# A hybrid decoder layer on one core: projection blocks interleaved with the HGRN2 levels, the gate sums moved, two turned blocks in two PSUM banks

**Profiler page.** The page is one execution under the profiler, slowest core; times in us unless marked ns, Lnnn a source line. Parts: engine busy times, 40 slices in busy tenths (PEclk is TensorE's granted clock), DMA queues, the critical chain, the costliest instruction groups (busy, mean ns, idle before and its releaser), DMA issues.

```text
span 1238.7 us, 15497 instructions
## 1 busy us (share of the span) xinstructions
PE 1044.2 (84%) x6100; PEld 546.7 (44%) x6100; DVE 453.2 (37%) x810; ACT 209.3 (17%) x388; POOL 123.8 (10%) x138
## 2 busy tenths in 40 slices
PE   3798999999999974777888999983689999999910
PEld 1685345454554433563455545542333333333300
DVE  5363111601102109966867332226111222222137
ACT  5200000020001320344464210110000000000002
POOL 1001100000000020201000021120100000000045
PEclk9798999999999995586999999995689999999965
DMA  9626730110110000007000000002977739647665
GB/s 387 238 69 203 205 120 1 51 52 1 51 52 0 1 1 3 2 2 309 32 1 1 1 34 34 35 28 67 423 307 261 295 122 363 243 164 283 225 227 214
DMA packets 47071, 158.11 MB, mean 128 GB/s; under 512 B 3178, under 2 KB 27770, under 8 KB 41507
## 3 DMA queue, kind: packets, MB, share of 16 engines
q1 hardware_dynamic: 32864, 98.09, 21.1%
q10 hardware_dynamic: 6628, 33.24, 7.0%
q0 software_dynamic: 7520, 25.95, 6.3%
HBM read 227.26 MB, written 21.23 MB: 201 GB/s over the span
## 4 chain that ended last, share of the span: by engine, by line
PE 77%; DVE 12%; issue 3%; DMA 3%; POOL 2%; ACT 2%; ACTq 0%; POOLq 0%; SPq 0%; DVEq 0%
PE psum L1362 17%; PE psum L1713 13%; PE psum L1643 9%; PE psum L1700 7%; PE psum L1358 7%; PE psum L1356 3%; PE psum L1572 2%; PE psum L1590 2%; PE psum L1688 2%; POOL region_a L514 2%; DMA region_d<-in_gate_up 2%; PE psum L1662 1%; PE psum L1324 1%; PE psum L1605 1%; PE psum L1576 1%
## 5 line engine op out<-in xcount | busy, mean ns | idle before, releaser
L1362 PE MATMUL psum<-region_b,region_c 128*128 128x512 f32 x480 | 209.5, 596 | 0.0
L1362 PEld LDWEIGHTS psum<-region_b,region_c 128*128 128x128 f32 x480 | 91.1, 191 | 113.4 <-issue 113.0
L1713 PE MATMUL psum<-region_d,region_c 128*64 128x512 f32 x384 | 87.5, 609 | 5.2 <-DMA region_d<-in_gate_up 5.2
L1713 PE MATMUL psum<-region_a,region_c 128*64 128x512 f32 x384 | 86.7, 604 | 2.3 <-ACT region_c L717 2.3
L1643 PE MATMUL psum<-region_c,region_d 128*128 128x512 f32 x192 | 86.8, 595 | 0.0
L1358 PE MATMUL psum<-region_c,region_b 128*128 128x384 f32 (+1 forms) x256 | 83.6, 489 | 0.0
L1236 DVE TENSOR_TENSOR region_d<-region_d,psum 128x256 f32<-128x256 f32 x24 | 10.1, 421 | 162.2 <-ACT region_d L727 162.2
L1358 PEld LDWEIGHTS psum<-region_c,region_b 128*128 128x128 f32 x256 | 48.5, 190 | 34.2 <-issue 0.2
L1230 DVE TENSOR_TENSOR region_c<-psum,region_e 128x1024 f32<-128x1024 f32 x24 | 29.4, 1225 | 71.4 <-PE psum L1700 71.4
L1643 PEld LDWEIGHTS psum<-region_c,region_d 128*128 128x128 f32 x192 | 35.9, 190 | 42.7 <-issue 42.7
L1713 PEld LDWEIGHTS psum<-region_d,region_c 128*64 128x64 f32 x384 | 27.3, 140 | 56.9 <-issue 56.9
(11 more groups left out here) (347 smaller groups left out, 1337.4 us busy)
## 6 DMA issues: line engine op xcount, KB each, us to landing
region_a<-in_gate_up SPq DMA_DIRECT2D x24, 2048.0 KB
region_d<-in_gate_up SPq DMA_DIRECT2D x24, 2048.0 KB
region_a<-in_down ACTq DMA_DIRECT2D x24, 1024.0 KB
region_d<-in_down ACTq DMA_DIRECT2D x24, 1024.0 KB
region_d<-in_ada_w SPq DMA_DIRECT2D x16, 1024.0 KB, 7.3
y_d<-region_c ACTq DMA_DIRECT2D x24, 512.0 KB, 2.8
region_c<-in_w_in SPq DMA_DIRECT2D x6, 1536.0 KB, 7.2
region_d<-in_x SPq DMA_DIRECT2D x4, 1024.0 KB, 10.4
```

The source lines that it names most:

```text
L1362: mm = pe.matmul(bank(u % WIN_BANKS), ring[:, k, m * P:(m + 1) * P], hT[:, k, 512 * h:512 * h + 512], start=(k == 0), stop=(k == KD - 1))
L1713: mm = pe.matmul(bank(j % 2)[SUB * c:SUB * c + SUB], rowT[j % 2][:, k, SUB * c:SUB * c + SUB], wgu[2 * (j % 2) + c][:, k], start=(k == 0), ...
```

**Starting point.**

| what | value |
|---|---|
| median of 3 runs | 1237.96 us (1235.47 to 1238.0) |
| the profiled execution's own time, and its span | 1240.57 us, 1238.7 us |
| PE (TensorE) busy | 1044.2 us, 84% |
| DVE (VectorE) busy | 453.2 us, 37% |
| ACT (ScalarE) busy | 209.3 us, 17% |
| POOL (GpSimd) busy | 123.8 us, 10% |
| chain that ended last | PE 77%, DVE 12%, issue 3%, DMA 3%, POOL 2%, ACT 2% |

**Reference program.**

```python
D_MODEL, SEQ, DEPTH, BATCH = 1024, 1024, 1, 1
FOX_HEADS, FOX_HEAD_DIM, Q_BLOCK = 6, 64, 128
HGRN_HEADS, HGRN_KEY_DIM, HGRN_VAL_DIM = 6, 64, 64

def fox_attention(q, k, v, log_f):
    cum = cumsum(log_f, axis=1)                  # the gate sums
    for blk in range(seq // Q_BLOCK):            # 128 queries at a time
        lo, hi = blk * Q_BLOCK, (blk + 1) * Q_BLOCK
        logits = einsum('bhqd,bhkd->bhqk', q[lo:hi], k[:hi]) * scale
        logits = logits + cum[lo:hi, None] - cum[None, :hi]
        outs.append(softmax(where(causal, logits, -inf)) @ v[:hi])

def _hgrn2_chunk(state, chunk):
    q, k, v, log_f = chunk
    b = cumsum(log_f, axis=2)
    decay = exp(where(causal, b[t] - b[s], -inf))   # per key channel
    scores = einsum('bhtd,bhsd,bhtsd->bhts', q, k, decay)
    o = scores @ v + (q * exp(b)) @ state
    new_state = exp(b_last) * state + (k * exp(b_last - b)).T @ v

def reference(...):
    h = rms_norm(x, norm_mix_w) * (1 + sc_m) + sh_m
    z = h @ w_in                                  # 1024 x 2950, all projections
    fq, fk, fv, ff, su, hq, hf, hi, hg = split(z)
    o_fox  = rms_norm(fox_attention(fq, fk, fv, log_sigmoid(ff + bias)))
    o_s5   = rms_norm(s5_mixer(su, ...))
    o_hgrn = hgrn2_mixer(hq, hf, hi, hg, ...)     # per head RMS norm, silu(hg)
    x = x + g_m * (concatenate([o_fox, o_s5, o_hgrn]) @ w_out)
    x = x + g_f * moe_ffn(rms_norm(x) * (1 + sc_f) + sh_f)   # 16 experts, 2 per token
    return rms_norm(x, final_norm_w)
```

**Patch.** It puts the last six projection blocks and the levels into one sequence: block 0, the turning of the gates, block 1, then level 0, and a further block before each of the levels 1 to 4. VectorE takes the gates' sums between its copies of blocks 0 and 1; the gates' logarithm moves on ScalarE into the evictions of `fq`, and the wait of VectorE for it ahead of the level loop moves with it. For this the zero-padded queries `qz`, the score blocks `s_blk` and the sums lie elsewhere, the levels use the PSUM banks 4 to 7 instead of 0 to 3, and the memset of the score tiles stays behind the last block. In the attention's first 12 pairs both heads' turned probabilities lie side by side in banks 4 and 5, TensorE turns both before any values product, and ScalarE copies the second head's. VectorE lays `pick16` out ahead of its last HGRN2 multiplications, and the first logits wait for fewer results.

```diff
 lmask = sb("lmask", len(NARROW) * BLK // 2, I32)
-idle16 = sb("idle16", 512, BF16)
+decay16 = sb("decay16", T, BF16)
 ident, ones = cst[:, C_ID:C_ID + P], cst[:, C_ONE:C_ONE + P]
...
 fq, fk = cut(ra, 0, HG_M, T), cut(ra, 3072, HG_M, T)
-decay16 = ra[:, 7680:8192].bitcast(BF16)
...
-qz = [cut(rc, 0, 2, T), cut(rb, 0, 2, T), cut(rb, 2048, 2, T)]
-s_blk = cut(rb, 4096, len(HG_U), 4, 2 * BLK).rearrange("p u n (g t) -> p u n g t", g=2)
...
+qz = [cut(ra, 6144 + 2048 * m, 2, T) for m in range(HG_M)]
+s_blk = cut(rc, 0, len(HG_U), 4, 2 * BLK).rearrange("p u n (g t) -> p u n g t", g=2)
 sT = [cut(rc, 2048 + 1024 * u, 4, 2 * P).rearrange("p n (g t) -> p n g t", g=2) for u in range(len(HG_U))]
...
 cHg = cut(rd, 3072, HG_M, T)
-cum, cum_rest = ra[0:FOX_H, 8192:8192 + T], ra[0:FOX_H, 9216:9216 + T]
-cum16 = ra[0:FOX_H, 10240:10752].bitcast(BF16)
-HB_T, HB_S, HB_O = [4, 5, 6, 7, 4, 5], [0, 1, 2], [6, 7, 3, 4, 5, 0]
+cum, cum_rest = rc[0:FOX_H, 1536:1536 + T], rc[0:FOX_H, 2560:2560 + T]
+cum16 = rc[0:FOX_H, 3584:4096].bitcast(BF16)
+HB_T, HB_S, HB_O = [0, 1, 2, 3, 0, 1], [4, 5, 6], [7, 2, 3, 0, 1, 4]
...
     pool.wait_ge(sem("decay_zero"), 1)
-    pool.wait_ge(sem("win_mm"), unit_range("fq")[-1] + 1)
     for m in range(HG_M):
-        if m == 1:
-            pool.wait_ge(sem("win_mm"), len(UNITS))
         for g in range(2):
...
             pool.wait_ge(sem("hg_laid"), 2 * m + g + 1)
+    pool.wait_ge(sem("win_mm"), len(UNITS))
+    pool.wait_ge(step("cum_done"), nth("cum_done"))
     pool.memset(rc[:, 2048:8192], 0.0).then_inc(sem("hg_laid"), 1)
...
-    def take(name, out_of):
-        for u in unit_range(name):
+    def take(name, out_of, part=slice(None)):
+        for u in unit_range(name)[part]:
             g, where = UNITS[u]
...
     act.activation(s5_gate.rearrange("p s n -> p (s n)"), bank(4, 4), ACT.Sigmoid).then_inc(step("s5_gate"), 1)
-    take("fq", lambda w, b: [(fq[:, w[0], 512 * w[1]:512 * w[1] + 512], b, ACT.Copy, FOX_D ** -0.5)])
+    fq_out = lambda w, b: [(fq[:, w[0], 512 * w[1]:512 * w[1] + 512], b, ACT.Copy, FOX_D ** -0.5)]
+    take("fq", fq_out, slice(0, 1))
+    act.wait_ge(sem("flog"), 1)
+    for c, (f, src, sc, bias) in enumerate(((ACT.Abs, flog, 1.0, 0.0), (ACT.Exp, fln, -1.0, 0.0), (ACT.Ln, fln, 1.0, 1.0))):
+        act.activation(fln, src, f, scale=sc, bias=bias).then_inc(sem("fln"), 1)
+        act.wait_ge(sem("fln"), c + 1)
+    take("fq", fq_out, slice(1, None))
...
-    act.wait_ge(sem("flog"), 1)
-    for c, (f, src, sc, bias) in enumerate(((ACT.Abs, flog, 1.0, 0.0), (ACT.Exp, fln, -1.0, 0.0), (ACT.Ln, fln, 1.0, 1.0))):
-        act.activation(fln, src, f, scale=sc, bias=bias).then_inc(sem("fln"), 1)
-        act.wait_ge(sem("fln"), c + 1)
...
             last = act.copy(sT[u][a:a + BLK, :, :, a + BLK:a + 2 * BLK],
-                            bank(u % 4)[a:a + BLK, 0:256].rearrange("p (n g t) -> p n g t", n=4, g=2))
+                            bank(4 + u % 4)[a:a + BLK, 0:256].rearrange("p (n g t) -> p n g t", n=4, g=2))
         last.then_inc(sem("wide_taken"), 1)
...
         act.wait_ge(sem("hg_mm"), 7 * 6 + u + 1)
-        act.copy(sT[u][0:64, :, :, 64:P], bank((6 + u) % 4)[0:64].rearrange("p (n g t) -> p n g t", n=4, g=2)).then_inc(sem("wide_taken"), 1)
+        act.copy(sT[u][0:64, :, :, 64:P], bank(4 + (6 + u) % 4)[0:64].rearrange("p (n g t) -> p n g t", n=4, g=2)).then_inc(sem("wide_taken"), 1)
         spread(u, 1)
...
         i = pairs[p][0]
-        if i < 4:
+        if i < 4 and g == 0:
             return
...
             act.wait_ge(sem("f_pv"), p - 1)
+        if i < 4:
+            act.copy(probT[p % 2][g][:, 0:i + 1], bank(5)[:, 0:(i + 1) * P].rearrange("p (k q) -> p k q", q=P)).then_inc(sem("fT_act"), 1)
+            return
         act.copy(probT[p % 2][g][:, 4:i + 1], bank(5)[:, 0:(i - 3) * P].rearrange("p (k q) -> p k q", q=P)).then_inc(sem("fT_act"), 1)
...
-    def take(name, out_of):
-        for u in unit_range(name):
+    def take(name, out_of, part=slice(None)):
+        for u in unit_range(name)[part]:
             g, where = UNITS[u]
...
     dve.tensor_tensor(s5_y, s5_y, b3(srstd, S5_W), ALU.mult).then_inc(step("s5_o"), 1)
+    dve.wait_ge(sem("fln"), 3)
+    dve.scalar_tensor_tensor(out=flog, in0=flog, scalar=0.0, in1=fln, op0=ALU.min, op1=ALU.subtract).then_inc(sem("flog"), 1)
     dve.wait_ge(step("s5_o_tr"), nth("s5_o_tr"))
...
-    take("fk", lambda w, b: [(fk[:, w[0], 512 * w[1]:512 * w[1] + 512], b)])
...
-    dve.wait_ge(sem("fln"), 3)
-    dve.scalar_tensor_tensor(out=flog, in0=flog, scalar=0.0, in1=fln, op0=ALU.min, op1=ALU.subtract).then_inc(sem("flog"), 1)
     dve.wait_ge(sem("mask_in"), 16)
...
     dve.tensor_copy(neg16[:], cst[:, C_NEG:C_NEG + P]).then_inc(sem("mask16"), 1)
-    dve.memset(idle16[:], 0.0).then_inc(sem("mask16"), 1)
...
+    fk_out = lambda w, b: [(fk[:, w[0], 512 * w[1]:512 * w[1] + 512], b)]
+    take("fk", fk_out, slice(0, 1))
+    cumulated()
+    take("fk", fk_out, slice(1, 2))
     for k in range(8):
+        if 1 <= k <= 4:
+            take("fk", fk_out, slice(k + 1, k + 2))
         for u, (m, r) in enumerate(HG_U):
             dve.wait_ge(sem("hg_mm"), 6 * k + u + 1)
-            b = bank((6 * k + u) % 4)
+            b = bank(4 + (6 * k + u) % 4)
             if k == 0:
...
             grown(k, 5)
-        if k == 6:
-            cumulated()
     dve.wait_ge(sem("hf_grown"), 7 * 6)
...
         dve.tensor_tensor(cHg[:, m, rs], bank(HB_O[u]), hgate[:, m, rs], ALU.mult).then_inc(sem("hg_gated"), 1)
+    dve.wait_ge(sem("hg_gated"), len(HG_U))
+    dve.tensor_copy(pick16[0:96], cst[0:96, C_DIAG:C_DIAG + FOX_H].unsqueeze(2).to_broadcast([96, FOX_H, P])).then_inc(sem("mask16"), 1)
     for u, (m, r) in enumerate(HG_U):
...
-    dve.wait_ge(sem("hg_gated"), len(HG_U))
-    dve.tensor_copy(pick16[0:96], cst[0:96, C_DIAG:C_DIAG + FOX_H].unsqueeze(2).to_broadcast([96, FOX_H, P])).then_inc(sem("mask16"), 1)
...
         p, g = u // 2, u % 2
+        if p < 12 and g == 1:
+            return
         dve.wait_ge(sem("f_T"), u + 1)
...
-    def project(name):
-        for u in unit_range(name):
+    def project(name, part=slice(None)):
+        for u in unit_range(name)[part]:
             g, where = UNITS[u]
...
     mm.then_inc(step("s5_o_tr"), 1)
-    project("fk")
...
                     q = qz[m][:, :, ts]
-                    o = bank(s % 4)[b, w * n:w * n + w]
+                    o = bank(4 + s % 4)[b, w * n:w * n + w]
                     if k == 0:
...
                     t0 = 512 * r + P * n + a
-                    mm = pe.matmul(bank(s % 4)[a:a + x, 2 * x * n:2 * x * n + 2 * x].rearrange("p (g t) -> p g t", g=2),
+                    mm = pe.matmul(bank(4 + s % 4)[a:a + x, 2 * x * n:2 * x * n + 2 * x].rearrange("p (g t) -> p g t", g=2),
                                    hk[:, m, t0:t0 + x], qz[m][:, :, t0 + x:t0 + 2 * x], start=True, stop=True)
...
         pe.wait_ge(sem("keT_ready"), 6)
-        if HB_O[u] == 0:
+        if HB_O[u] == 4:
             pe.wait_ge(sem("hg_S"), 1)
...
-    pe.wait_ge(sem("ev_dve"), evacuated("dve", len(UNITS) - 1))
-    pe.wait_ge(sem("ev_act"), evacuated("act", len(UNITS) - 1))
+    project("fk", slice(0, 1))
     pe.wait_ge(sem("s5_done"), 4)
-    for k in range(6):
-        narrow_scores(k)
-    wide_scores(6, 32)
     pe.wait_ge(sem("flog"), 2)
...
     mm.then_inc(step("f_tr"), 1)
+    project("fk", slice(1, 2))
+    pe.wait_ge(step("cum_done"), nth("cum_done"))
+    narrow_scores(0)
+    for k in range(1, 5):
+        project("fk", slice(k + 1, k + 2))
+        narrow_scores(k)
+    pe.wait_ge(sem("ev_dve"), evacuated("dve", len(UNITS) - 1))
+    pe.wait_ge(sem("ev_act"), evacuated("act", len(UNITS) - 1))
+    narrow_scores(5)
+    wide_scores(6, 32)
     wide_scores(7, 64)
-    pe.wait_ge(step("cum_done"), nth("cum_done"))
     for u in range(4):
...
-    pe.wait_ge(sem("hg_powers"), 12)
-    pe.wait_ge(sem("mask16"), 4)
+    pe.wait_ge(sem("hg_powers"), 10)
+    pe.wait_ge(sem("mask16"), 3)
...
+    def copied(n):
+        small, large = min(n, 24), max(n - 24, 0)
+        return (small + 1) // 2 + large, small // 2 + large
...
+    def wait_copied(n):
+        if n:
+            a, b = copied(n)
+            pe.wait_ge(sem("fT_dve"), a)
+            if b:
+                pe.wait_ge(sem("fT_act"), b)
...
         pe.wait_ge(sem("f_norm"), u + 1)
-        if u >= 1:
-            pe.wait_ge(sem("fT_dve"), u)
-            before = sum(pairs[v // 2][0] >= 4 for v in range(u))
-            if before:
-                pe.wait_ge(sem("fT_act"), before)
+        if p >= 12:
+            wait_copied(u)
+        elif g == 0:
+            wait_copied(2 * p)
+        o = 2048 + (512 * g if p < 12 else 0)
         for kb in range(pairs[p][0] + 1):
-            mm = pe.transpose(psum[:, 2048 + kb * P:2048 + (kb + 1) * P], prob[p % 2][g][:, kb * P:(kb + 1) * P], ident)
+            mm = pe.transpose(psum[:, o + kb * P:o + (kb + 1) * P], prob[p % 2][g][:, kb * P:(kb + 1) * P], ident)
```

(17 more changed lines are left out.)

**After the run.** Change in run time: -3.5%.

The changed kernel takes 1194.36 us (median of 4 runs, 1192.23 to 1195.35) against 1237.98 us for the kernel before (4 runs, 1235.47 to 1240.79): 43.6 us less, a ratio of 0.9645 with a 95% interval of 0.962 to 0.967. The forecast was 1200 us, 38 us less.

What follows compares the result with a forecast made beforehand. The prediction took the six fk blocks as bound by PE and the levels by DVE. Its terms, 28 + 6.5 + 2 + 3 - 1.5 = 38 us saved, gave 1200 us, with a range of 1191 to 1215 us.

Steps and rivals of the forecast that it cites:

- The main cause: Projection blocks and levels: overlapping them starts level 0 on DVE at about 431, 35 us earlier; most of four blocks hides.
- The price of a block between two levels: Levels with blocks between: each block costs DVE about 1 us waiting and a 0.7 us copy, 7 us for four.
- The wait for the logarithm: Ahead of level 0: DVE starts at 465.9 after waiting for ACT's logarithm; no size of its own was given.
- The end of level 5: Levels: after the cost of the moved blocks, level 5 ends 28 us earlier.
- The sums of the gates: Behind level 6: the sums, 7.3 us before, move under block 1, saving 6.5 us; ACT's copies may hold back a little.
- The front of the attention: Ahead of the attention: DVE has one operation less behind its last multiplications, about 1 to 2 us, summed as 2.
- The short pairs: Attention's short pairs: ACT takes half of the copies, which should save some 3 us.
- Memsets beside VectorE: Memsets that now run beside DVE: a loss of 1 or 2 us, summed as 1.5.
- The clock: Interleaved levels: if it fell, blocks take 13.7 us, four cost 28 us more, time about 1240 us; expected to hold.

**Why the prediction was right, and where its terms missed.**

- **The main cause: the last projection blocks and the HGRN2 levels run at the same time.** The forecast was that the six blocks were bound by TensorE, the levels by VectorE, and that four of the blocks would fit into VectorE's time. It held. With all six blocks put back ahead of the levels, and everything else as changed, the kernel took 1212.3 us against 1194.4: 18.0 us of the 43.6 are the overlap. The other parts that were tried one at a time gave 8.7 us (the logarithm, put alone into the kernel before), 5.7 (the gates' sums) and 7.7 (the turned blocks), both taken out of the changed kernel; the four make 40.1 us, which leaves 3.5 for the front of the attention and for chance, as far as such parts can be added. In the interleaved stretch of 41.10 us TensorE was busy for 37.42 and VectorE for 37.09, where before a stretch of 41.00 us in the levels had VectorE busy throughout and TensorE for 20.48.
- **The price of a block between two levels** was put at 7 us for four: a wait of about 1 us and a copy of 0.7 each. VectorE waited 0.9, 0, 1.95 and 1.1 us for them, 4.0 in all, and each copy took 0.69; the levels 0 to 5 took 7.0 us longer than before. When TensorE was through with the levels 0 to 3, VectorE had 6.2, 7.1, 5.2 and 6.0 us of them left, where the forecast had 6 each time, and the block that followed took 7.1. The longest wait follows a gap of 1.44 us on TensorE inside a level, which the profile puts down to no other engine; without it the price would have been lower.
- **The wait for the logarithm** was counted in the forecast inside the earlier start of level 0, not by itself. It is a large part: with the logarithm alone moved in the kernel before, it took 1229.45 us instead of 1238.15, and level 0 began right behind the last block. VectorE had waited 9.8 us: ScalarE's two table loads and three short activations took 3.4 us, but stood in its queue behind eight copies of 5.1 us together, and these behind GpSimd's zeroing of the queries, which began after the last block.
- **The end of level 5 was to come 28 us earlier**; measured from VectorE's copy of the S5 results ahead of the first block, it came 28.8 us earlier.
- **The sums of the gates** were to give 6.5 us. Between the ends of level 5 and level 7 the trace shows 7.4 us less, their full length. With them put back behind level 6 the kernel took 1200.0 us, only 5.7 us more. The sums then cost 7.4 us behind level 6 and 1.1 more behind level 7, but at the front 2.3 us are saved: in the changed kernel they end 1.3 us after block 1, and the turning of the gates (0.9 us) stands between two blocks. The forecast let the sums run under block 1 and counted nothing for them there. That its 6.5 us lies within 1 us of the measured 5.7 is luck: too little behind level 6, and nothing at the front.
- **The front of the attention** was put at 2 us and gave 3.4: 27.6 us from the end of level 7 to the first maxima before, 24.3 after. The layout of `pick16` in front of the last multiplications and the early first logits are about 2 us of it (a cast of 0.55 us and a wait of 1.52 us are gone from the place); most of the rest lies in the state products and comes with the sums: with the sums put back behind level 6, and the attention as changed, it was 25.4 us. The layout and the early logits were not tried alone.
- **The short pairs** (the attention's first 12 pairs of a query block and a pair of heads) were the term most mis-sized: 3 us were forecast. With the turned blocks handled as before the kernel took 1202.0 us, 7.7 us more; the trace before to after shows 5.5 us. At the full clock a pair of three blocks took 3.5 us with one PSUM place and one copying engine and 2.4 to 3.0 us with two. In the forecast only the copies that ScalarE takes over were counted; that TensorE no longer stops between the two heads' transposes (0.5 us in such a pair) was not. The low clock was shorter too, by estimates from the mean clock some 13 us of the first 37 after, 18 of 42 before and 23 of 45 in the run with the old handling; its part was not separated, nor that of the PSUM place from that of the copying engine and the order.
- **Memsets beside VectorE** were put at 1 to 2 us of loss. The memset of the score tiles (5.23 us, from 470.12) ran beside level 4, and there the operations kept their times: 0.68 us for the 128x512 product, 0.42 us for the 128x256 one, as without it. The zeroing of the queries (5.96 us, from 417.27) ran beside the sums, and one operation of theirs took 1.44 us instead of 0.68. That is 0.8 of the 1.33 us for which level 0 waited, and all that the traces show of this term: the loss came, at half the size, and through the sums and not in the levels.
- **The clock** was named as the way to the other side: at the low level a block would take 13.7 us and the time would be about 1240 us (28 us for four blocks, and some 12 for a slower start of the attention, for which the forecast gave no reason). It held at 1.00 from 428.9 to 470, with TensorE at nine tenths busy, and the blocks took 7.1 us each. Where the levels stand alone, with the blocks ahead of them, it was 0.50 and TensorE busy 19.93 of 38 us. The level loop needed about 52 us either way: 52.0 and 52.1 at the low clock without blocks inside, and 58.9 less the 6.8 of the four blocks' waits and copies at the full one. Its pace is VectorE's, so the clock mattered only for the blocks.

The forecast of 1200 us was 5.6 us above the measured time. By the trace the largest shares of that are the short pairs (2.5 us more than forecast), the 1.5 us put down for the memsets, whose real loss is already inside the other figures of the trace, the front of the attention (1.4) and the sums behind level 6 (0.9).

**What to carry to other kernels.**

Two neighbouring stages with different limits, each with the other's engine idle, can be worth most when their pieces alternate: here 18.0 us, twice as much as any other part that was tried. The piece fits if it is about as long as the work that the bound engine has in hand when the other is through (5.2 to 7.1 us of VectorE's here, against a block of 7.1). Look at what ends the first wait of a stage: a short operation that is ready early but stands late in a busy queue cost 8.7 us here, and moving it took no new buffer. Where one engine turns two operands and another copies them, look for the stop between the two turns: a PSUM bank and a copying engine for each removed it here (5.5 us by the traces, 7.7 by the run without them).

**What the runs showed of the hardware that was not expected.**

VectorE and GpSimd held each other up only for some operations. A VectorE multiplication by a column's scalar of 128x512 took 0.49 us alone, but 1.60 and 2.38 us while GpSimd ran two multiplications or additions of 128x1024; each ended within 0.3 us of the end of GpSimd's operation. In the changed kernel's timeline, VectorE's rows and then GpSimd's:

```profile
549.27 1.60 DVE L1063 TENSOR_SCALAR region_d<-region_d,small 128x512 f32<-128x512 f32 x1
...
550.98 2.38 DVE L1063 TENSOR_SCALAR region_d<-region_d,small 128x512 f32<-128x512 f32 x1
...
555.26 0.49 DVE L1063 TENSOR_SCALAR region_d<-region_d,small 128x512 f32<-128x512 f32 x1
```

```profile
548.24 2.35 POOL L476 TENSOR_TENSOR region_d<-region_d,region_e 128x1024 f32<-128x1024 f32 x1 [21.24 <-DMA region_e<-in_norms]
550.67 2.41 POOL L478 TENSOR_TENSOR region_d<-region_d,region_e 128x1024 f32<-128x1024 f32 x1
```

The kernel before has the same on operations of 128x384 (0.78 and 2.31 us from 587.97, 0.42 alone), and TensorE waited 1.8 us after and 2.3 us before for what follows. Beside GpSimd's memset of the queries the second operation of the sums, a multiplication by a scalar of 6x1024, took 1.44 us, and 0.68 us where GpSimd was idle. Products of two SBUF operands beside the memset of the score tiles were not slowed, and beside GpSimd's copies the 128x256 one took 0.62 instead of 0.42 us. The Trainium skill, page "SBUF — State Buffer", section "SBUF: two separate sides", describes one port pair shared by the two engines as an exclusive lock: the operation that starts first has it for the whole instruction, and VectorE needs it in its 2-port modes, or for two SBUF inputs beside a GpSimd operation that reads SBUF. The trace agrees in that the multiplication by a scalar ended right behind GpSimd's operation each time (2.38 against 0.49 us) and that the memset of the score tiles, which reads nothing, left the two-input products at 0.68 and 0.42 us; that the multiplication by a scalar runs in such a mode, no run shows. Beside GpSimd's copies, which read SBUF, the 128x256 product was longer and the 128x512 one kept its 0.68 us; which engine had the ports first there, the trace does not show.
